# One encoder block on eight cores: each 2 MiB pair of weight pieces loaded by two transfers of 64 partitions instead of one of 128

## The chip, the cores and the metric

The kernel runs on the eight cores of one Trainium2 chip. Every core holds 64 of the 512 tokens, reads all weights of the block from memory (HBM) and writes its own 64 rows of the output; nothing passes between cores. The metric is device time in microseconds (us) of the slowest core, median of several runs.

## What is computed

One transformer-like block with three parallel mixers and a feed-forward layer, all in float32. Cut to what matters here:

```
h = rms_norm(x);  z = h @ w_in                      # 1024 -> 5376 columns
oa = window_attention(q, k, v, bias, sinks);        ya = oa @ w_branch_a
ox = memory_attention(qx, mem @ w_mem_kv);          yx = ox @ w_branch_x
op = multiscale_pool(pin) (windows 2, 4, 8, 16);    yp = op @ w_branch_p
x  = x + rms_norm((g0*ya + g1*yx + g2*yp) @ w_out)  # g = sigmoid of z's last 3072 columns
h  = rms_norm(x)
x  = x + rms_norm((silu(h @ w_gate) * (h @ w_up)) @ w_down)   # d_ff = 2816
```

With 64 tokens a core does few multiplications for each weight, and the weights are most of what it reads: some 73 MB of float32 on every core.

## The kernel before, in words

**Pieces.** The host cuts the weights into 70 pieces of 128 partitions by 2048 floats (8 KiB a partition, 1 MiB a piece) in the order in which TensorE uses them. SBUF has 16 slots of one piece each (`slots`); piece p lives in slot p mod 16.

**Pairs.** Pieces 2 to 57 go in pairs: the host lays the two pieces of a pair side by side, so that a partition's 16 KiB lie together in memory, and one transfer of 128 partitions by 4096 floats (2 MiB) fills two neighbouring slots. There are 28 pairs. The two pieces ahead of them and nine behind them are loaded by themselves, and the last three pieces in 2, 2 and 5 parts.

```python
RUNS = [(p, 1) for p in range(PAIRED[0])]
RUNS += [(p, GROUP) for p in PAIRED[::GROUP]]
RUNS += [(p, 1) for p in range(RUNS[-1][0] + GROUP, WHOLE)]
```

**Loads.** SyncE (SP) issues all loads in this order from `load_run`, on one DMA queue (q1 in the profile). Ahead of a load into a used slot it waits for `piece_used`, which TensorE counts up once with the last matmul of every piece; the first seven pairs need no such wait. Between the first pairs SP also issues the loads of `mem_rows` (1 MiB) and `map_w` (256 KiB).

**Arrival.** A transfer adds 16 to the semaphore of the first slot that it fills, `slot_in[at]`. TensorE waits in `arrived(p)` for the count that `ARRIVAL` names, 16 for each load that the slot has had so far, and then multiplies from the slot: `wide`, `narrow`, `both_rows`, `mk_piece`, `mv_piece` (their matmuls stand on L534, L547, L588 and L597 of the profile) and, for the down projection, `down` (L748).

**The end.** When the result is ready, SP stores its first 512 columns from partitions 0 to 63 of `x_own` (L244), and ScalarE its last 512 from partitions 64 to 127 (L377, on a queue of its own, q10). Each store is 64 partitions by 2 KiB, 128 KiB.

Of the kernel before, what the change touches and what calls it, by code (L numbers as in the profile page):

```python
# [15 lines left out]
P = 128  # L16
# [22 lines left out]
SLOTS = 16  # L39
# [14 lines left out]
RUNS = [(p, 1) for p in range(PAIRED[0])]  # L54
RUNS += [(p, GROUP) for p in PAIRED[::GROUP]]
RUNS += [(p, 1) for p in range(RUNS[-1][0] + GROUP, WHOLE)]
ARRIVAL = {}
for first, n in RUNS:
    rounds = 1 + sum(f % SLOTS == first % SLOTS for f, _ in RUNS if f < first)
    assert first % SLOTS + n <= SLOTS  # L60
    ARRIVAL |= {first + i: (first % SLOTS, 16 * rounds) for i in range(n)}

# [17 lines left out]
def encoder_chunk(nc, x, mem, weights, row, w_map, out):  # L82
    base = 16512
    at = [base]
    place = {}

    def sb(name, shape, offset=None):
        size = 4 * int(np.prod(shape[1:]))
        if offset is None:
            offset = at[0]  # L90
            at[0] += (size + 31) // 32 * 32
        place[name] = offset
        return nc.alloc_sbuf_tensor_at(name, shape, F32, offset=offset)

    slots = sb("slots", [P, SLOTS, PIECE])
# [50 lines left out]
    with ExitStack() as ctx:  # L146
# [3 lines left out]
        def sem(name):  # L150
            return ctx.enter_context(nc.semaphore(name))
# [8 lines left out]
        slot_in = [sem(f"slot_in{i}") for i in range(SLOTS)]  # L160
# [60 lines left out]
        @block.sync  # L221
        def _(sp):
            def load_run(first, n):
                if first + n > SLOTS:
                    sp.wait_ge(piece_used, first + n - SLOTS)
                at = first % SLOTS
                rows = weights[P * first:P * (first + n), :].rearrange("(p n) c -> p (n c)", n=n)
                sp.dma_start(slots[:, at:at + n, :].rearrange("p n c -> p (n c)"), rows).then_inc(slot_in[at], 16)

            sp.dma_start(x_in_rows[:, :], x).then_inc(x_in, 16)  # L230
            for first, n in RUNS:
                load_run(first, n)
                if first <= 2 < first + n:
                    sp.dma_start(mem_rows[:, :, :], mem.rearrange("(p m) d -> p m d", m=MT)).then_inc(mem_in, 16)
                if first <= 4 < first + n:
                    sp.dma_start(map_w[:, :, :], w_map.rearrange("p (g d) -> p g d", g=POOL_GROUPS)).then_inc(map_in, 16)
            for p in PARTS:
                sp.wait_ge(piece_used, p - SLOTS + 1)
                for i in range(len(PARTS[p]) - 1):
                    cols = slice(PARTS[p][i], PARTS[p][i + 1])  # L240
                    sp.dma_start(raw[p % SLOTS][:, cols], weights[P * p:P * p + P, cols]).then_inc(part_in[p, i], 16)  # L241

            sp.wait_ge(result_ready, 1)
            sp.dma_start(out[:, 0:512], x_own[0:CHUNK, :]).then_inc(stored, 16)  # L244
            sp.wait_ge(stored, 32)
# [626 lines left out]
```

## Time and profile before

| | |
|---|---|
| median of 3 runs | 237.6 us (237.06 to 237.67) |
| the profiled execution's own time | 237.64 us |
| its span on the slowest core (core 4) | 235.8 us |
| spans of the eight cores | 232.8 to 235.8 us |
| mean granted TensorE clock, cores 0 to 3 and 4 to 7 | 0.954 and 0.892 |
| TensorE (PE) busy | 204.4 us, 87% |
| read from memory by a core | 75.30 MB, 320 GB/s over the span |

The profile follows one execution on the slowest core. The time is 1.8 us more than the span, which runs from the first to the last instruction. The weights' queue moves 75.42 MB; the 28 pairs are 28 times 2048 KB of them. "DMA share" is the mean busy share of the core's 16 DMA engines; a packet is one contiguous run that one engine moves, here mostly one partition's row, or the small write with which an engine reports that its share has landed.

### The profile page before, as it was taken

What the parts mean: (1) busy time and instruction counts of PE and PEld (TensorE: products, weight loads), DVE (VectorE), ACT (ScalarE), POOL (GpSimd) and SP (SyncE); (2) the same over time, 40 slices, a digit from 0 to 9 for tenths busy, and PEclk for the clock granted to TensorE, in tenths of its full rate; (3) what the DMA queues carried; (4) which work ended last, traced back from release to release, by engine and by line L of the source; (5) the groups of instructions that cost most, each with busy time, mean ns of one, the idle gap of its engine ahead of it and who ended that gap; (6) DMA issues with size and microseconds to landing.
All of it is one profiled execution on the core that took longest, in us unless ns stands there. A gap on an engine that the chain in (4) does not pass through costs nothing.

```text
span 235.8 us, 2988 instructions; the slowest of 8 cores (232.8 to 235.8 us)
## 1 busy us (share of the span) xinstructions
PE 204.4 (87%) x1319; PEld 117.0 (50%) x1319; DVE 29.7 (13%) x65; ACT 33.6 (14%) x83; POOL 7.7 (3%) x24
## 2 busy tenths in 40 slices
PE   3989999999999999998669599998769879777772
PEld 1468955887453363332122156554445446556551
DVE  0520044013300200001230210000000000000003
ACT  3401401001611222110000101411111111200001
POOL 1100124000000000000000000000000000000000
PEclk9999999999999999999956959888888888888886
DMA  7999999999999999999999999999999999999951
GB/s 207 303 303 347 325 322 347 350 333 331 339 353 331 350 334 336 325 328 342 353 336 334 350 349 336 335 342 339 342 350 345 340 327 357 329 342 309 323 157 44
DMA packets 7518, 75.74 MB, mean 321 GB/s; under 512 B 849, under 2 KB 1105, under 8 KB 2385
## 3 DMA queue, kind: packets, MB, share of 16 engines
q1 hardware_dynamic: 7424, 75.42, 95.4%
q8 instruction: 10, 0.16, 0.3%
q10 hardware_dynamic: 82, 0.14, 0.2%
q14 instruction: 2, 0.02, 0.0%
HBM read 75.30 MB, written 0.26 MB: 320 GB/s over the span
## 4 chain that ended last, share of the span: by engine, by line
PE 51%; DMA 43%; DVE 3%; SPq 1%; ACT 0%; issue 0%; POOL 0%; DVEq 0%
DMA slots<-in_weights 41%; PE z L534 20%; PE u L588 6%; PE s L597 6%; PE z L547 6%; PE t L579 2%; PE s L641 2%; PE u L616 1%; DMA row_in<-in_row 1%; PE s L748 1%; SPq L241 1%; PE t L609 1%; PE u L710 1%; PE s L624 1%; PE s L668 1%; DVE x_own L494 1%
## 5 line engine op out<-in xcount | busy, mean ns | idle before, releaser
L534 PE MATMUL z<-slots,hT 128*64 128x256 f32 x352 | 49.5, 444 | 7.9 <-DMA slots<-in_weights 7.3
L534 PEld LDWEIGHTS z<-slots,hT 128*64 128x64 f32 x352 | 28.0, 158 | 26.0 <-DMA slots<-in_weights 9.0
L534 PE MATMUL z<-slots,xT 128*64 128x512 f32 (+1 forms) x160 | 32.6, 554 | 0.0
L748 PE MATMUL s<-slots,fT 128*64 128x128 f32 (+1 forms) x176 | 21.9, 376 | 6.6 <-DMA slots<-in_weights 6.6
L748 PEld LDWEIGHTS s<-slots,fT 128*64 128x64 f32 x176 | 13.9, 154 | 13.2 <-issue 7.3
L534 PEld LDWEIGHTS z<-slots,xT 128*64 128x64 f32 x160 | 10.9, 137 | 17.3 <-issue 16.1
L588 PE MATMUL u<-memT,slots 128*128 128x256 f32 x64 | 14.2, 381 | 0.0
L597 PE MATMUL s<-slots,memT 128*128 128x512 f32 x32 | 14.2, 595 | 0.0
L547 PE MATMUL z<-slots,xT 128*128 128x256 f32 x48 | 13.3, 444 | 0.8 <-DVE xT L383 0.8
L588 PEld LDWEIGHTS u<-memT,slots 128*128 128x128 f32 x64 | 12.0, 190 | 2.4 <-issue 0.8
L297 ACT ACTIVATE z_rows<-z,x_rstd 128x256 f32<-128x256 f32 x11 | 5.2, 474 | 54.2 <-PE z L534 47.2
L547 PEld LDWEIGHTS z<-slots,xT 128*128 128x128 f32 x48 | 10.8, 229 | 3.1 <-DVE xT L383 1.2
L514 DVE TENSOR_TENSOR fT<-silu_gate,t 128x128 f32<-128x128 f32 x11 | 3.2, 287 | 60.6 <-ACT silu_gate L359 60.6
L534 PE MATMUL z<-slots,mergedT 128*64 128x512 f32 x32 | 9.6, 766 | 0.8 <-DVE mergedT L489 0.8
L748 PE MATMUL z<-slots,fT 128*64 128x128 f32 x88 | 10.0, 305 | 0.0
L597 PEld LDWEIGHTS s<-slots,memT 128*128 128x128 f32 x32 | 5.9, 190 | 7.1 <-issue 7.1
L579 PE MATMUL t<-ident,z_rows 128*128 128x128 f32 x33 | 7.4, 311 | 0.0
L534 PE MATMUL z<-slots,oaT 128*64 128x512 f32 x32 | 7.0, 592 | 0.0
L579 PEld LDWEIGHTS t<-ident,z_rows 128*128 128x128 f32 x33 | 3.7, 146 | 6.4 <-issue 6.1
L748 PEld LDWEIGHTS z<-slots,fT 128*64 128x64 f32 x88 | 6.9, 157 | 0.0
L534 PE MATMUL z<-slots,opT 128*64 128x512 f32 x16 | 4.6, 701 | 2.0 <-DMA slots<-in_weights 2.0
L534 PEld LDWEIGHTS z<-slots,mergedT 128*64 128x64 f32 x32 | 2.7, 174 | 7.2 <-issue 6.0
(142 smaller groups left out, 127.3 us busy)
## 6 DMA issues: line engine op xcount, KB each, us to landing
slots<-in_weights SPq DMA_DIRECT2D x28, 2048.0 KB, 38.2
slots<-in_weights SPq DMA_DIRECT2D x11, 1024.0 KB, 42.9
slots<-in_weights SPq DMA_DIRECT2D x4, 512.0 KB, 29.9
mem_rows<-in_mem SPq DMA_DIRECT2D x1, 1024.0 KB, 17.9
slots<-in_weights SPq DMA_DIRECT2D x3, 256.0 KB, 25.6
x_in_rows<-in_x SPq DMA_DIRECT2D x1, 560.0 KB, 4.2
map_w<-in_w_map SPq DMA_DIRECT2D x1, 256.0 KB, 25.0
slots<-in_weights SPq DMA_DIRECT2D x2, 128.0 KB, 19.2
```

Source lines behind the costliest of these rows:

```text
L241: sp.dma_start(raw[p % SLOTS][:, cols], weights[P * p:P * p + P, cols]).then_inc(part_in[p, i], 16)
L297: act.activation(rows_of(name)[:, 0:cols], z_of(name)[:, 0:cols], ACT.Copy, scale=scale).then_inc(z_copied, 1)
L494: return dve.scalar_tensor_tensor(out=x_own[:, :], in0=y_rows[:, :], scalar=stats[rstd][:, 0:1], in1=x_own[:, :], op0=ALU.mult, op1=ALU.add)
L514: dve.tensor_tensor(fT[:, 2 * i:2 * i + 2, :], silu_gate[i % 2][:, :, :], up, ALU.mult).then_inc(f_ready, 1)
L534: ins = pe.matmul(dst[CHUNK * b:CHUNK * b + CHUNK, :], rows, w[:, at + size * b:at + size * b + size], start=first, stop=last)
L547: ins = pe.matmul(z_of(name)[:, 0:256], xT[:, k, :], w[:, 256 * k:256 * k + 256], start=(k == 0), stop=(k == KT - 1))
L579: ins = pe.transpose(t_of(name)[:, P * j:P * j + P], rows[:, P * j:P * j + P], ident[:, :])
L588: ins = pe.matmul(u[:, h // 2, N_MEM * (h % 2):N_MEM * (h % 2) + N_MEM], w[:, at:at + P], memT[:, k, :], start=(k == 0), stop=(k == KT - 1))
L597: ins = pe.matmul(s[:, m, :], memT[:, k, P * m:P * m + P], w[:, at:at + 512], start=(k == 0), stop=(k == KT - 1))
L609: pe.matmul(t[0][half, 0:SINKS], ones[:, :], row_in[:, 0:SINKS], start=True, stop=True)
L641: ins = pe.matmul(s[CHUNK * h:CHUNK * h + CHUNK, g // 16, cols], hot[:, TAPS * g:TAPS * g + CHUNK], taps[:, :, PAIRS * h:PAIRS * h + PAIRS ...
L748: ins = pe.matmul(down_bank(lo, hi)[CHUNK * b:CHUNK * b + CHUNK, :], fT[:, j, :], w[:, at + apart * b:at + apart * b + hi - lo], start=(j ...
```

## The change

Each pair is now loaded by two transfers, one of partitions 0 to 63 and one of partitions 64 to 127, each of 64 rows of 16 KiB (1 MiB). Both add 16 to the pair's semaphore, so a slot's count grows by 32 with each pair, and TensorE waits for both halves as it waited for the whole. Single pieces and the parts are loaded as before. Layout, slots, and the order of the pieces stay.

```diff
 for first, n in RUNS:
-    rounds = 1 + sum(f % SLOTS == first % SLOTS for f, _ in RUNS if f < first)
+    loads = n + sum(m for f, m in RUNS if f < first and f % SLOTS == first % SLOTS)
     assert first % SLOTS + n <= SLOTS
-    ARRIVAL |= {first + i: (first % SLOTS, 16 * rounds) for i in range(n)}
+    ARRIVAL |= {first + i: (first % SLOTS, 16 * loads) for i in range(n)}
...
                 rows = weights[P * first:P * (first + n), :].rearrange("(p n) c -> p (n c)", n=n)
-                sp.dma_start(slots[:, at:at + n, :].rearrange("p n c -> p (n c)"), rows).then_inc(slot_in[at], 16)
+                dst = slots[:, at:at + n, :].rearrange("p n c -> p (n c)")
+
+                for lo in range(0, P, P // n):
+                    sp.dma_start(dst[lo:lo + P // n, :], rows[lo:lo + P // n, :]).then_inc(slot_in[at], 16)
```

SP's instructions at the start of the program, before the change (line, what is moved, partitions by floats, how many in a row):

```order
L230 DMA x_in_rows<-in_x 128x1120
L228 DMA slots<-in_weights 128x2048 x2
L228 DMA slots<-in_weights 128x4096
L234 DMA mem_rows<-in_mem 128x2048
L228 DMA slots<-in_weights 128x4096
L236 DMA map_w<-in_w_map 128x512
L228 DMA slots<-in_weights 128x4096 x26
```

The same stretch of SP with the change:

```order
L233 DMA x_in_rows<-in_x 128x1120
L231 DMA slots<-in_weights 128x2048 x2
L231 DMA slots<-in_weights 64x4096 x2
L237 DMA mem_rows<-in_mem 128x2048
L231 DMA slots<-in_weights 64x4096 x2
L239 DMA map_w<-in_w_map 128x512
L231 DMA slots<-in_weights 64x4096 x52
```

The 28 transfers of 128x4096 have become 56 of 64x4096 in the same places; `mem_rows` now has one more issue ahead of it and `map_w` two. The other engines' instructions and their order are the same.

## Rows read from the trace of the kernel before

**Rows 1.** The page: engines, then 40 slices of the span (tenths busy, GB/s).

```profile
PE 204.4 (87%) x1319; PEld 117.0 (50%) x1319; DVE 29.7 (13%) x65; ACT 33.6 (14%) x83; POOL 7.7 (3%) x24
...
DMA  7999999999999999999999999999999999999951
GB/s 207 303 303 347 325 322 347 350 333 331 339 353 331 350 334 336 325 328 342 353 336 334 350 349 336 335 342 339 342 350 345 340 327 357 329 342 309 323 157 44
```

**Rows 2.** DMA from 12.1 to 190.8 us: packets, MB, share of 16 engines.

```profile
DMA packets 4387, 60.43 MB, mean 338 GB/s; under 512 B 480, under 2 KB 480, under 8 KB 608
...
q1 hardware_dynamic: 4377, 60.28, 99.5%
```

**Rows 3.** The chain that ended last: by engine, then its long transfers (start, us).

```profile
PE 51%; DMA 43%; DVE 3%; SPq 1%; ACT 0%; issue 0%; POOL 0%; DVEq 0%
...
89.34 27.14 DMA slots<-in_weights
...
149.32 41.43 DMA slots<-in_weights
...
197.70 29.22 DMA slots<-in_weights
```

**Rows 4.** PE's waits for weights: total us, times, longest.

```profile
PE z L534 <- DMA slots<-in_weights: 10.3, 8, 2.0
PE s L748 <- DMA slots<-in_weights: 6.6, 8, 1.5
```

**Rows 5.** The page, DMA issues: how many, KB each, median us to landing.

```profile
slots<-in_weights SPq DMA_DIRECT2D x28, 2048.0 KB, 38.2
...
result<-x_own SPq DMA_DIRECT2D x1, 128.0 KB, 2.4
result<-x_own ACTq DMA_DIRECT2D x1, 128.0 KB, 2.7
```

**Rows 6.** SP's waits, 12 to 190 us: total us, times, longest.

```profile
SPq L228 <- PE z L534: 133.7, 27, 13.2
SPq L228 <- PE z L547: 11.6, 1, 11.6
SPq L228 <- PE u L588: 8.5, 1, 8.5
SPq L228 <- PE s L597: 8.4, 1, 8.4
```

**Rows 7.** The weights' issues on SP: ns min/median/max, first and last start us.

```profile
L228 SPq DMA_DIRECT2D slots<-in_weights x39: 327/328/13468, 1.2 to 175.9; - x39
L241 SPq DMA_DIRECT2D slots<-in_weights x9: 1003/2625/7532, 189.5 to 214.2; - x9
```

**Rows 8.** DMA from 233.85 to 234.5 us: SP's store, out of partitions 0 to 63.

```profile
DMA packets 63, 0.13 MB, mean 195 GB/s; under 512 B 1, under 2 KB 1, under 8 KB 63
...
q1 hardware_dynamic: 62, 0.12, 92.7%
```

**Rows 9.** DMA from 234.55 to 235.1 us: ScalarE's store, partitions 64 to 127.

```profile
DMA packets 96, 0.13 MB, mean 242 GB/s; under 512 B 31, under 2 KB 31, under 8 KB 96
...
q10 hardware_dynamic: 79, 0.13, 61.8%
```

**Rows 10.** DMA from 222 to 230 us, 40 slices of 0.2 us: engines' busy tenths.

```profile
DMA  9999899999797999684484654554333321110000
```

**Rows 11.** DMA from 234.91 to 235.4 us: the last reports of landing.

```profile
DMA packets 13, 0.00 MB, mean 8 GB/s; under 512 B 11, under 2 KB 11, under 8 KB 13
...
q10 hardware_dynamic: 13, 0.00, 3.4%
```

## The prediction, made before the changed kernel ran

> **What bounds the kernel now.** I read the page's slices first, then the DMA view of the stretch in which the pairs are loaded, then the chain, the waits of TensorE and of SP, and last the two stores, because they are the only transfers of 64 partitions in this trace. The slices [rows 1] show 16 DMA engines that are never idle from the second slice to the last two, at an almost level rate. Between 12.1 us and 190.8 us, where nearly all pairs land, the core takes in 60.43 MB at 338 GB/s, and its weights' queue keeps the engines 99.5% busy [rows 2]: 21.1 GB/s for each of 16 engines. TensorE is close behind with 204.4 us busy [rows 1]. The chain that ended last is shared between the two, PE 51% and DMA 43%, and from 89 us on three long transfers of 27.14, 41.43 and 29.22 us carry it [rows 3]. TensorE itself waits for weights 10.3 + 6.6 = 16.9 us in all [rows 4]. So the loads have no slack to give: a slower stream of weights moves the end by nearly as much as it loses, while a faster one gains at most about those 16.9 us before TensorE's own work is the bound.
>
> **The amount at stake.** The 28 pairs are 28 x 2048 KB [rows 5], that is 28 x 2.097 = 58.72 MB. At 338 GB/s they take 173.7 us, 6.20 us a pair. Every per cent of that rate is worth 1.7 us.
>
> **What the change adds, piece by piece.**
>
> Issues on SP: 28 more. An issue that isn't held takes 0.328 us [rows 7], so 28 x 0.328 = 9.2 us. SP waits 133.7 + 11.6 + 8.5 + 8.4 = 162 us for slots in the same stretch [rows 6], and a pair is issued 38.2 us before it lands [rows 5]; the issues lie in that waiting. If that cover were gone, each pair would be 0.33 us late, 9.2 us in all. At the start the loads of `mem_rows` and `map_w` slip by one and two issues, with as much cover. I cost this at nothing.
>
> A held issue: the nine part loads take up to 7.5 us each to issue, and one issue of L228 took 13.5 us [rows 7]. SP then stands still because the queue takes no more. The DMA engines are busy all the while [rows 1], so a full queue costs nothing; twice as many transfers may fill it with half the bytes. Today 38.2 us at 338 GB/s are 12.9 MB ahead of the engines; half of that is still some 19 us of work. Nothing else is queued behind SP that is needed earlier, so again nothing.
>
> Reports of landing: each transfer ends with a small write from each of 16 engines (480 packets under 512 B in the stretch, 30 transfers of 16 [rows 2]), so every engine has 28 more. The last 13 packets of the run, 11 of them such reports, take 3.4% of 16 x 0.49 us = 0.27 us, at most 21 ns each [rows 11]: 28 x 21 ns = 0.6 us for the run as an upper bound, nearer 0.3 us when the two larger packets among them are taken off.
>
> Rate while a half is written: this is the term that decides. The 16 engines now work together on 64 partitions, then on the other 64. The trace has no load of that kind. Its nearest rows are the two stores of 64 partitions by 2 KiB, and they disagree. SP's store, out of partitions 0 to 63, has 62 packets that keep the engines busy 92.7% of 0.65 us: 0.927 x 16 x 0.65 / 62 = 155 ns for 2048 bytes, 13.2 GB/s an engine, 211 GB/s for 16 [rows 8]. ScalarE's store, out of partitions 64 to 127 and right behind it, has some 63 data packets in 61.8% of 16 x 0.55 us: 86 ns each, 23.7 GB/s an engine, 380 GB/s for 16 [rows 9]. The first looks like 16 engines that get in each other's way at 64 partitions; the second, which was issued beside it, may have had its data read ahead while the first was still going out. These are stores and not loads, and each lasts only four packets an engine; they are still the only rows with this shape.
>
> The Trainium skill speaks against this change: "SBUF — State Buffer", section "Door 1: The DMA port swizzle", says that partitions 0 to 63 reach only 8 of the 16 ports, and gives 196 GB/s for them at 1 MiB against 328 GB/s for all 128; by 196 GB/s the sum would be an estimated 299.6 us for the pairs and a time of about 364 us. By that rule the two halves of a pair serialise at half the ports, as "DMA: Bandwidth & Descriptors", section "Rules for kernel authors", also says. The first store agrees with it (211 GB/s) and the second doesn't (380 GB/s).
>
> So I take the two ends as follows. If all 16 engines are always in the same half, a pair takes 2.097 / 211 = 9.94 us, 3.74 us more than now; 28 pairs cost 104.6 us. If the halves never meet, because one of two engines that would share a way is always in the other half, a pair takes 6.20 us and the change costs nothing. What stands between is the share c of the time in which the sharing engines are in the same half: the cost is c x 104.6 us.
>
> The choice of c: all engines take the transfers in one order from one queue, so they enter the first half together, and only what drift they already have keeps them apart. At the end of the weights the engines fall idle one after another, from about 225 to 229 us [rows 10]: after the whole run the 16 of them are spread over some 4 us. Two of 16 are then on average a third of that apart, 1.3 us, and less earlier, about half as much over the run's mean. A half takes 3.1 us at today's pace. So c lies between 1 - 1.3 / 3.1 = 0.58 and 1 - 0.65 / 3.1 = 0.79. A pair counts as landed only when the last engine has written its share, so the engines that are least apart set the pace, which draws c upward. I take 0.75: 0.75 x 104.6 = 78.5 us.
>
> **The sum.** Against the profiled execution's 237.64 us (the median of the runs is 237.6): 237.64 + 78.5 + 0.3 = 316.4 us. What follows the last weight, some 6 us, stays. The time that TensorE waited for weights already (16.9 us) isn't to be used up, since the DMA engines were never idle and the stream itself gets longer.
>
> **The rivals.**
>
> Full lockstep, c from 0.9 to 1: for it speaks the common queue, against it the 4 us of spread [rows 10]. It costs 94 to 104.6 us: 332 to 342 us. This is the pages' rule above, priced from the first store.
>
> Mostly apart, c from 0.1 to 0.6: engines drift in every stretch, and whoever is ahead of its neighbour enters the other half first and stays ahead. It costs 10 to 63 us: 248 to 300 us, for c = 0.3 269 us. That the present spread is as large as a half speaks for it; that the slowest engine counts speaks against it.
>
> No change: the write side of a load isn't what makes the first store slow, and the 338 GB/s hold. Left are at most 0.6 us of reports: 237.6 to 238.2 us. The second store's 380 GB/s, more than the loads need, speaks for it.
>
> Faster: an engine moves 21.1 GB/s in the stretch but 23.7 GB/s in the second store [rows 2, 9], so something on the reading side holds the loads back, presumably 16 engines that read in rows 16 KiB long at one fixed distance, beside seven other cores. With 64 rows a transfer an engine has four rows instead of eight, and other addresses are read at the same time. At 380 GB/s the pairs would take 154.5 us, 19 us less, of which TensorE can use 16.9: 221 us at the best; with 345 GB/s, the level that several slices reach [rows 1], 170.2 us and so 3.5 us less, 234 us. It decides from a rate of 340 GB/s on, where 0.3% of the time is gained. No row shows such a gain from shorter transfers.
>
> **How the numbers follow.** A measurement of this kernel can tell about 0.3%, 0.7 us, from no change. Chances: c from 0.6 to 0.9, time 300 to 332 us, 0.36, the likeliest, with 316 us as its middle; full lockstep 332 to 343 us, 0.14; mostly apart 247 to 300 us, 0.30; no change 0.11; faster 0.08; beyond all of it 0.01. Slower is thus 0.81, same 0.11, faster 0.08. The range from 247 to 343 us takes in the three slow cases and leaves out about 0.2. The likeliest case's own range is 300 to 332 us.
>
> **What would show it.** Right: the stretch of the pairs at 225 to 270 GB/s with the engines still 99% busy; the queue's busy time the same per cent with the same bytes, so longer packets; a pair landing every 8 to 9.5 us; the chain three quarters or more DMA; TensorE's waits for weights near 80 to 95 us over many pairs; 80 instead of 52 issues on q1 and 448 packets more, all of them under 512 B. Wrong: 338 GB/s in the same stretch (the halves don't get in each other's way); engines that are idle in mid-run (the queue or SP, not the engines, would be the cause); or a rate over 340 GB/s with TensorE waiting less than 16.9 us.

## The result, and the profile after

The changed kernel took 336.67 us (median of 6 runs, 335.71 to 339.61) where the kernel before took 237.63 us beside it (6 runs, 236.58 to 238.39): 1.420 times as long, with a 95% interval of 1.416 to 1.4235. The loss is 99.0 us. Runs come in a fast and a slow state, and the times of the experiments below are of fast runs: one of three with the middle cut, one of two with every second pair halved, three of four with four pairs halved, and all runs of the others. The profiled execution took 337.75 us, its span on core 5, the slowest, 336.0 us.

The page after, engines and 40 slices, as in [rows 1]:

```profile
PE 237.2 (71%) x1319; PEld 125.3 (37%) x1319; DVE 29.8 (9%) x65; ACT 33.6 (10%) x83; POOL 7.7 (2%) x24
...
DMA  7999999999999999999999999999999999999991
GB/s 195 260 232 215 193 217 218 209 215 218 218 213 217 215 215 215 218 217 209 218 218 213 213 215 218 214 220 220 218 217 217 218 218 215 244 373 323 332 346 42
DMA packets 7967, 75.75 MB, mean 225 GB/s; under 512 B 1297, under 2 KB 1553, under 8 KB 2833
```

The DMA engines are as busy as before, but a slice moves some 215 GB/s instead of 335. The four slices ahead of the last, in which the single pieces and the parts are loaded by all 128 partitions at a time, are back above 320 GB/s. So the same engines in the same run are slow while halves are loaded and quick behind them.

The DMA view from 20 to 285 us, where the halves are loaded, answers to [rows 2]:

```profile
DMA packets 4555, 57.27 MB, mean 216 GB/s; under 512 B 883, under 2 KB 883, under 8 KB 1011
...
q1 hardware_dynamic: 4545, 57.12, 100.8%
```

216 GB/s with 16 engines that are busy all the time: 13.5 GB/s an engine instead of 21.1. A pair takes 2.097 MB / 216 GB/s = 9.71 us instead of 6.20, so 28 pairs lose 98.1 us, which is the whole loss but for 1 or 2 us.

The waits of TensorE, as in [rows 4] (total us, times, longest):

```profile
PE z L537 <- DMA slots<-in_weights: 74.4, 21, 4.6
PE s L751 <- DMA slots<-in_weights: 6.6, 6, 1.5
...
PE z L550 <- DMA slots<-in_weights: 1.4, 1, 1.4
```

82.4 us instead of 16.9, nearly all of the difference ahead of matmuls that read halved pairs. Two rows of the chain after show one of these waits and the matmuls behind it (start, us, what), and the chain's line by engine is to be compared with [rows 3]:

```profile
PE 51%; DMA 22%; another core or an unknown queue 19%; SPq 4%; DVE 2%; issue 1%; ACT 0%; POOL 0%; DVEq 0%
...
221.95 3.81 another core or an unknown queue
...
225.80 6.07 PE z L537 x32
```

The same stretch in TensorE's timeline names what ended the wait, in brackets with the idle time:

```profile
225.80 6.07 PE L537 MATMUL z<-slots,hT 128*64 128x256 f32 x32 [3.85 <-DMA slots<-in_weights]
```

So what the chain calls an unknown queue is a load of a pair. The same holds for the chain's other pieces of that name that last 2 us or more: each lies ahead of matmuls of L537 that the timeline shows waiting for a load. The 19% are, nearly all, loads under another name.

Stages after (us, busy times, granted TensorE clock, DMA share, GB/s):

```profile
19.00:293.20 274.20, 191.18 (x957) 94.31 (x956) 22.52 (x46) 24.48 (x63) 6.03 (x13) 0.80 1.01 216
293.20:330.00 36.80, 29.98 (x310) 21.25 (x312) 0.86 (x3) 3.50 (x9) 0.00 (x0) 0.92 0.94 324
```

TensorE's busy time rose from 204.4 to 237.2 us with the same 1319 instructions, at a mean granted clock of 0.80 in the long stretch, in which 22 of its waits are for weights. That is no cause: the DMA engines were busy all through this stretch, and TensorE still waited 82 us for them.

### The profile page after: what moved, and what is told of

It is laid out like the page before. It is cut to its first block, busy times and chain, and to the rows that moved or that the text cites. A ratio compares the mean times of both kernels' runs of the same rounds, so it can differ in the third digit from the quotient of the medians.

```text
span 336.0 us, 3016 instructions; the slowest of 8 cores (327.3 to 336.0 us)
## 1 busy us (share of the span) xinstructions
PE 237.2 (71%) x1319; PEld 125.3 (37%) x1319; DVE 29.8 (9%) x65; ACT 33.6 (10%) x83; POOL 7.7 (2%) x24
## 2 busy tenths in 40 slices
DMA packets 7967, 75.75 MB, mean 225 GB/s; under 512 B 1297, under 2 KB 1553, under 8 KB 2833
## 3 DMA queue, kind: packets, MB, share of 16 engines
q1 hardware_dynamic: 7872, 75.42, 97.6%
## 4 chain that ended last, share of the span: by engine, by line
PE 51%; DMA 22%; another core or an unknown queue 19%; SPq 4%; DVE 2%; issue 1%; ACT 0%; POOL 0%; DVEq 0%
PE z L537 37%; DMA slots<-in_weights 22%; PE u L591 5%; PE s L600 4%; PE t L582 2%; SPq L244 2%; SPq L231 1%; PE s L751 1%; PE u L713 1%; PE s L671 1%; DVE x_own L497 0%; PE u L681 0%; PE s L690 0%; PE u L781 0%
## 5 line engine op out<-in xcount | busy, mean ns | idle before, releaser
L537 PE MATMUL z<-slots,hT 128*64 128x256 f32 x352 | 61.4, 525 | 32.2 <-DMA slots<-in_weights 31.6
L537 PE MATMUL z<-slots,xT 128*64 128x512 f32 (+1 forms) x160 | 45.6, 719 | 22.3 <-DMA slots<-in_weights 22.3
L537 PEld LDWEIGHTS z<-slots,hT 128*64 128x64 f32 x352 | 33.8, 192 | 57.2 <-DMA slots<-in_weights 33.8
L537 PEld LDWEIGHTS z<-slots,xT 128*64 128x64 f32 x160 | 12.8, 168 | 48.3 <-DMA slots<-in_weights 27.4
L751 PE MATMUL s<-slots,fT 128*64 128x128 f32 (+1 forms) x176 | 18.7, 331 | 6.8 <-DMA slots<-in_weights 6.6
L537 PE MATMUL z<-slots,oaT 128*64 128x512 f32 x32 | 11.1, 843 | 8.8 <-DMA slots<-in_weights 8.8
L537 PE MATMUL z<-slots,mergedT 128*64 128x512 f32 x32 | 11.5, 884 | 5.1 <-DMA slots<-in_weights 4.3
L537 PEld LDWEIGHTS z<-slots,oaT 128*64 128x64 f32 x32 | 3.0, 192 | 16.7 <-DMA slots<-in_weights 10.6
L537 PE MATMUL z<-slots,opT 128*64 128x512 f32 x16 | 6.4, 938 | 3.6 <-DMA slots<-in_weights 3.6
L537 PE MATMUL z<-slots,oxT 128*64 128x512 f32 x16 | 6.1, 910 | 3.8 <-DMA slots<-in_weights 3.8
L537 PEld LDWEIGHTS z<-slots,mergedT 128*64 128x64 f32 x32 | 3.0, 198 | 12.5 <-DMA slots<-in_weights 5.8
```

The source lines that it names most:

```text
L537: ins = pe.matmul(dst[CHUNK * b:CHUNK * b + CHUNK, :], rows, w[:, at + size * b:at + size * b + size], start=first, stop=last)
L751: ins = pe.matmul(down_bank(lo, hi)[CHUNK * b:CHUNK * b + CHUNK, :], fT[:, j, :], w[:, at + apart * b:at + apart * b + hi - lo], start=(j ...
```

## The experiments

Four theories stood at the start, named as in the expectations: A, the 64 partitions of a half are reached over half of the ways and the engines share them as long as they are in the same half; B, the cost comes with the number or size of the transfers; C, the rate goes with the number of partitions in a transfer; D (later R), the reading side. Times are beside runs of the kernel before on the same chip, 236.3 to 237.3 us. Where a pair comes in three or four transfers, `ARRIVAL` counts them; where rows lie in another order in memory, the host lays them so. The diffs leave both out.

**Cut by columns.** Both transfers have all 128 partitions and half of the columns.

```diff
-                for lo in range(0, P, P // n):
-                    sp.dma_start(dst[lo:lo + P // n, :], rows[lo:lo + P // n, :]).then_inc(slot_in[at], 16)
+                for lo in range(0, PIECE * n, PIECE):
+                    sp.dma_start(dst[:, lo:lo + PIECE], rows[:, lo:lo + PIECE]).then_inc(slot_in[at], 16)
```

> Each pair by two transfers of 1 MiB as in the changed kernel, but cut by columns: all 128 partitions, 8 KiB of each. Theory A (the 64 partitions of a half are reached over half of the ways, and the 16 engines, in step, share them two by two): nothing is shared, the time is that of the kernel before, 237 to 240 us. Theory B (the cost comes with the number or the size of the transfers: 56 of 1 MiB instead of 28 of 2 MiB): as slow as the changed kernel, about 337 us. Theory C (a transfer's rate goes with the number of its partitions): 237 to 240 us.

237.86 us, 1.0058 times the kernel before (1.0031 to 1.0085). DMA from 60 to 200 us:

```profile
DMA packets 6530, 47.62 MB, mean 340 GB/s; under 512 B 722, under 2 KB 722, under 8 KB 722
```

56 transfers of 1 MiB with 8 KiB rows cost 0.7 to 2.0 us, not 99. B falls: neither the issues nor the reports nor the size of a transfer is the cause.

**Quarters of 32 partitions.**

```diff
-                for lo in range(0, P, P // n):
-                    sp.dma_start(dst[lo:lo + P // n, :], rows[lo:lo + P // n, :]).then_inc(slot_in[at], 16)
+                size = P // 4 if n == 2 else P
+                for lo in range(0, P, size):
+                    sp.dma_start(dst[lo:lo + size, :], rows[lo:lo + size, :]).then_inc(slot_in[at], 16)
```

> Each pair by four transfers of 32 partitions (512 KiB). Theory A: each quarter lies in one group of 64 and has the same half of the ways, so the same 9.7 us a pair: 335 to 345 us. Theory B, a cost for each added transfer: three times the loss of the changed kernel, about 535 us. Theory C, a rate that goes with the partitions: 19 us a pair, about 600 us.

334.94 us (1.414, 1.4062 to 1.4218), as slow as halves and no slower. C falls, and B once more: twice the transfers and half the partitions in each change nothing. DMA from 60 to 200 us:

```profile
DMA packets 2773, 30.29 MB, mean 216 GB/s; under 512 B 924, under 2 KB 924, under 8 KB 924
...
q1 hardware_dynamic: 2769, 30.23, 100.8%
```

**Even and odd partitions.** Again 64 partitions by 16 KiB in each transfer, but every second one.

```diff
-                for lo in range(0, P, P // n):
-                    sp.dma_start(dst[lo:lo + P // n, :], rows[lo:lo + P // n, :]).then_inc(slot_in[at], 16)
+                for lo in range(n):
+                    sp.dma_start(dst[lo::n, :], rows[lo::n, :]).then_inc(slot_in[at], 16)
```

> Each pair by two transfers of 64 partitions, the even ones and the odd ones: every transfer now reaches partitions of both groups, 0 to 63 and 64 to 127. If it is the group of 64 that counts, as the middle transfer suggests, the time is that of the kernel before, 237 to 245 us. If smaller groups of partitions count, so that two engines meet in one of them also here (engine n has partitions 8n, 8n+2, 8n+4, 8n+6, and those 32 apart belong together), it is as slow as the changed kernel, 330 to 340 us. Theory C (rate by the number of partitions) gives 337 us too.

236.93 us, 0.9983 times the kernel before (0.9955 to 1.001): the whole loss is gone with the same count, size and number of rows. DMA from 60 to 200 us:

```profile
DMA packets 3936, 48.08 MB, mean 343 GB/s; under 512 B 732, under 2 KB 732, under 8 KB 732
...
q1 hardware_dynamic: 3928, 47.97, 99.7%
```

This cut changes both which partitions a transfer writes and which rows of memory it reads. The next two take these apart by another order of the rows in memory.

**Read every second row, write a half.**

```diff
-                for lo in range(0, P, P // n):
-                    sp.dma_start(dst[lo:lo + P // n, :], rows[lo:lo + P // n, :]).then_inc(slot_in[at], 16)
+                for lo in range(n):
+                    half = slice(lo * P // n, (lo + 1) * P // n)
+                    sp.dma_start(dst[half, :], rows[lo::n, :]).then_inc(slot_in[at], 16)
```

> Memory and partitions taken apart: the rows of each pair lie in another order in memory, so that a half transfer reads every second row of the pair's 2 MiB (as the even and odd transfers did) and writes partitions 0 to 63 or 64 to 127 (as the changed kernel does). Theory W (the writing side: which partitions a transfer reaches): as slow as the changed kernel, 330 to 342 us. Theory R (the reading side: which rows of memory the 16 engines read at a time): 236 to 240 us.

335.84 us (1.4218, 1.4152 to 1.4285).

**Read a half, write every second partition.**

```diff
-                    sp.dma_start(dst[half, :], rows[lo::n, :]).then_inc(slot_in[at], 16)
+                    sp.dma_start(dst[lo::n, :], rows[half, :]).then_inc(slot_in[at], 16)
```

> The converse: a half transfer reads one MiB that lies together (as in the changed kernel) and writes every second partition. Theory W: 236 to 240 us. Theory R: 330 to 342 us.

236.18 us (1.0006, 0.9968 to 1.0044). DMA from 60 to 200 us, first of the run that reads every second row, then of the run that writes every second partition:

```profile
DMA packets 2300, 30.16 MB, mean 215 GB/s; under 512 B 459, under 2 KB 459, under 8 KB 459
```

```profile
DMA packets 3939, 47.95 MB, mean 343 GB/s; under 512 B 734, under 2 KB 734, under 8 KB 734
```

What is read makes no difference and what is written makes all of it. R falls, W holds.

**Every second partition inside a half.** Four transfers of 32 partitions.

```diff
-                for lo in range(0, P, P // n):
-                    sp.dma_start(dst[lo:lo + P // n, :], rows[lo:lo + P // n, :]).then_inc(slot_in[at], 16)
+                for part in [slice(g + i, g + 64, 2) for g in (0, 64) for i in (0, 1)] if n == 2 else [slice(0, P)]:
+                    sp.dma_start(dst[part, :], rows[part, :]).then_inc(slot_in[at], 16)
```

> Each pair by four transfers of 32 partitions: the even ones of 0 to 63, the odd ones of 0 to 63, then the same of 64 to 127. If it is the group of 64 partitions that counts, every transfer lies in one group: 330 to 342 us. If transfers over neighbouring partitions were the slow ones, every second partition helps here too: 236 to 245 us. Theory R gives no clear number, since each transfer reads every second row of one MiB.

335.74 us (1.4214, 1.4151 to 1.4277). Neighbouring partitions aren't the trouble; the group of 0 to 63 or 64 to 127 is.

```profile
DMA packets 2773, 30.29 MB, mean 216 GB/s; under 512 B 924, under 2 KB 924, under 8 KB 924
...
q1 hardware_dynamic: 2769, 30.23, 100.9%
```

**The middle.** Partitions 32 to 95 together, then the two outer quarters.

```diff
-                for lo in range(0, P, P // n):
-                    sp.dma_start(dst[lo:lo + P // n, :], rows[lo:lo + P // n, :]).then_inc(slot_in[at], 16)
+                for lo, hi in ((32, 96), (0, 32), (96, P)) if n == 2 else ((0, P),):
+                    sp.dma_start(dst[lo:hi, :], rows[lo:hi, :]).then_inc(slot_in[at], 16)
```

> Each pair by three transfers: partitions 32 to 95 (1 MiB, 64 partitions), then 0 to 31, then 96 to 127 (512 KiB each). Theory A, if the ways belong to partitions 0 to 63 and 64 to 127: the middle transfer touches both groups and runs at the full rate (3.1 us), the two others at half of it (2.43 us each), 8.0 us a pair instead of 6.2: about 288 us. Theory B: more transfers than in the changed kernel, 337 us or more. Theory C: 64 partitions at half the rate, 32 at a quarter, 14.6 us a pair: about 470 us. Theory D (the reading side: rows of 1 MiB lie together instead of 2 MiB): no better than the changed kernel, 337 us or more.

310.88 us, between A's 288 us and the 337 us of B and D. DMA from 14 to 42 us, where the first pairs land (beside `mem_rows` and `map_w`), and then from 60 to 200 us:

```profile
DMA packets 817, 7.67 MB, mean 274 GB/s; under 512 B 173, under 2 KB 173, under 8 KB 301
```

```profile
DMA packets 2881, 34.29 MB, mean 245 GB/s; under 512 B 787, under 2 KB 787, under 8 KB 787
```

A's 8.0 us a pair would be 262 GB/s. The early stretch isn't far from it, the later one is worse, and from 200 to 250 us it is 225 GB/s. If the middle transfer were as slow as the outer ones, the rate would be some 216 GB/s from the start; so a transfer that reaches both groups does help, but less and less as the run goes on.

**Engines out of step.** If engines only got in each other's way while they are in the same half, half of them could be moved into the other half. Ahead of the first pair four transfers of 8 partitions by 16 KiB each are added, whose data isn't used.

```diff
             for first, n in RUNS:
+                if first == PAIRED[0]:
+                    spare = weights[0:64, :].rearrange("(p n) c -> p (n c)", n=2)
+                    for i in range(4):
+                        at = 14 - 2 * (i // 4)
+                        dst = slots[i % 4:32:4, at:at + 2, :].rearrange("p n c -> p (n c)")
+                        sp.dma_start(dst, spare[i % 4:32:4, :]).then_inc(pad_in, 16)
+                if first == 14:
+                    sp.wait_ge(pad_in, 16 * 4)
                 load_run(first, n)
```

> The changed kernel, and ahead of the first pair four small transfers of 8 partitions by 16 KiB (128 KiB each, into slots that are filled later; their data isn't used). Each of them should occupy 8 of the 16 engines, which so fall behind the other 8 by four rows of 16 KiB, a half transfer. Theory A with engines that otherwise keep in step: the two engines of a couple are now always in opposite halves and share nothing, 6.2 us a pair again: 240 to 250 us in all. If the 8 delayed engines are not one of each couple, nothing changes: about 340 us. Theories B, C and D: 337 us and the 2 to 3 us of the added loads, about 340 us.

347.55 us (1.4682, 1.4651 to 1.4712): slower by another 11 us, and no quicker in the stretch. DMA from 332 to 342 us, 40 slices of 0.25 us (busy tenths, GB/s), and from 100 to 300 us:

```profile
DMA  7899899999999989989776655555210000000000
GB/s 213 279 344 311 344 385 393 418 459 328 361 361 418 352 303 361 365 328 328 250 283 254 238 201 197 197 193 184 86 49 4 0 0 0 0 0 0 0 0 0
```

```profile
DMA packets 3324, 43.33 MB, mean 217 GB/s; under 512 B 656, under 2 KB 656, under 8 KB 656
```

The step of five tenths at the end of the first shows the two groups: one half of the engines is done while the other still has more than a microsecond to go. That they were apart in the stretch too is shown by the times at which the trace has the reports of landing, one from each engine for each half. In the changed kernel the 32 reports of the pair that lands at 157.8 us come as 16 and 16 (150.2 to 152.9 and 155.1 to 157.8 us). Here those of the same pair come as 8, 16 and 8 (155.9 to 157.6, 160.7 to 163.1 and 166.1 to 167.9 us): eight engines are a whole half behind the other eight, and pairs later in the stretch look the same. They were apart, and the rate stayed at 217 GB/s.

Part of the 11 us is the added half MiB, 2.4 us at this rate. Another part is a slow start: from 15 to 45 us the core takes in 5.06 MB at 169 GB/s, where the changed kernel takes in 6.42 MB at 214 GB/s, a difference of 6.3 us at the later rate. Why it starts so slowly stays open, as does the rest.

Eight delayed engines could be whole couples that share a way, so one engine and four were tried next, with transfers of one and of four partitions. The diff is against the run with eight; for four engines `i:16:4` stands for `i:4:4`:

```diff
-                        dst = slots[i % 4:32:4, at:at + 2, :].rearrange("p n c -> p (n c)")
-                        sp.dma_start(dst, spare[i % 4:32:4, :]).then_inc(pad_in, 16)
+                        dst = slots[i:4:4, 14:16, :].rearrange("p n c -> p (n c)")
+                        sp.dma_start(dst, spare[i:4:4, :]).then_inc(pad_in, 16)
```

> As the run with 8 delayed engines, but the four added transfers have one partition of 16 KiB each (64 KiB in all, not used), so that a single engine falls a half transfer behind. Theory A1 (the engines share the ways in fixed couples, each with one partner; the 8 delayed engines were four whole couples): one couple is taken apart, its two engines run at nearly twice the pace until the queue has nothing more for them and then idle; the share of busy engines in mid-run falls from 99% or more to about 94%, the time stays at 337 to 342 us, because the seven other couples set it. Theory A2 (a single limit of some 216 GB/s for all 16 engines while they load by half transfers, whatever the half): the share stays at 99% or more, the time at 337 to 342 us.

> As before with transfers of four partitions, so that four engines fall a half transfer behind. Theory A1: if the four belong to four couples, eight engines run ahead and idle, share about 75 to 82%; if they are two whole couples, nothing changes, 99% or more. Theory A2: 99% or more. Time 337 to 345 us by all of them.

One run each: 336.79 us and 346.5 us. DMA from 100 to 200 us with one delayed engine, and then with four:

```profile
DMA packets 1663, 21.82 MB, mean 218 GB/s; under 512 B 331, under 2 KB 331, under 8 KB 331
...
q1 hardware_dynamic: 1661, 21.79, 101.0%
```

```profile
DMA packets 1645, 21.56 MB, mean 216 GB/s; under 512 B 329, under 2 KB 329, under 8 KB 329
...
q1 hardware_dynamic: 1643, 21.53, 100.5%
```

The reports of one pair come as 15, 16 and 1 with one delayed engine (147.2 to 149.9, 152.0 to 155.2 and 160.0 us), and as 12, 16 and 4 with four (156.6 to 158.7, 161.3 to 163.6 and 166.2 to 166.9 us), so the delays lasted. No engine runs ahead and idles, with one delayed or with four. A1, fixed couples, falls; A2 holds as far as these runs go: while halves are loaded there are some 216 GB/s for all 16 engines, whichever of the halves each is in.

**Only some pairs halved.** Every second pair first, then four of 28, for which `split` is `first in (10, 24, 38, 52)`.

```diff
+    split = first in PAIRED and first % 4 == 2
+    SPLIT[first] = 2 if split else 1
...
-                for lo in range(0, P, P // n):
-                    sp.dma_start(dst[lo:lo + P // n, :], rows[lo:lo + P // n, :]).then_inc(slot_in[at], 16)
+                size = P // SPLIT[first]
+                for lo in range(0, P, size):
+                    sp.dma_start(dst[lo:lo + size, :], rows[lo:lo + size, :]).then_inc(slot_in[at], 16)
```

> Every second pair by two half transfers, the others whole. If the loss belongs to each split pair (3.5 us), 14 of 28 cost half of the 99 us: about 287 us. If engines need a run of half transfers to fall into step, or the whole pairs between pull them apart again, it is less: 255 to 275 us.

> Four pairs of the 28 (the 5th, 12th, 19th and 26th, six whole ones between) are loaded by half transfers, the others whole. Theory S1 (a split pair costs its own 3.5 us and nothing else): 237 + 14 = 251 us. Theory S2 (a split pair slows the whole ones next to it too, as in the run with every second pair split, where 14 split pairs cost some 87 us, 6.2 us each): 255 to 265 us. Theory S3 (once the engines have fallen out of step they stay slow): 290 to 325 us.

Every second pair: 317.39 us, 80 us more than the kernel before, most of what all 28 cost. Four pairs: 259.75 us (259.21 to 261.35; 1.1001 times, 1.0941 to 1.1062), 23 to 24 us more. Both are 5.7 to 5.9 us for each halved pair instead of 3.5, so S2's time came, and not those of S1 and S3. DMA of the run with four, from 20 to 200 us in slices of 4.5 us:

```profile
GB/s 348 334 332 357 284 215 197 411 357 313 353 335 346 335 306 211 200 291 419 342 317 331 353 335 335 204 229 186 320 402 331 306 330 353 324 346 204 215 197 299
```

Each halved pair makes a dip of about three slices, to some 190 to 230 GB/s, 13 us, though a pair at 216 GB/s takes 9.7; then the rate is back, and above 400 GB/s for a slice after three of the four dips. So on this core, the slowest, whole pairs that are in flight beside a halved one are slowed with it.

The cores differ, though. With four pairs halved the spans of the profiled execution are 247.6 to 257.4 us, with every second pair halved those of the 317.39 us run 270.7 to 315.1 us; before the change they were 232.8 to 235.8 us. The profiled execution with every second pair halved took 331.18 us. Its core 7 ended at 281.6 us and its core 1 at 329.0 us; GB/s from 30 to 230 us in slices of 5 us, first of core 7, then of core 1:

```profile
GB/s 229 220 288 305 213 242 347 216 216 367 213 213 367 213 223 331 249 216 285 292 213 256 324 216 226 351 213 216 356 220 218 321 272 223 288 308 213 259 334 226
```

```profile
GB/s 233 226 252 311 190 210 324 190 200 233 262 213 200 216 246 203 184 223 236 200 184 246 216 210 210 239 210 200 220 223 220 216 220 223 213 220 220 224 218 220
```

On core 7 the low rate comes and goes with the halved pairs, and its 47 us more than in the profile before (234.2 us) are 3.4 us for each of the 14: S1's price. There the 16 reports of a whole pair come close together, for one of them from 159.0 to 162.5 us. On core 1 those of a whole pair come from 159.4 to 183.5 us: its engines have drifted so far apart that some are in a halved pair while others are in the whole ones beside it, and the rate stays near 220 GB/s. So drift between engines doesn't give time back here; it goes with a halved pair slowing more of its neighbours. What drives the engines of some cores apart isn't shown.

## Why the prediction was right or wrong, point by point

**The bound: right.** The loads had no slack. The engines were busy in the stretch all the time at a lower rate, and the stretch's loss of 98.1 us came through to the end.

**Issues, held issues and reports, costed at nothing or 0.3 us: right.** The weights' queue has 448 packets more on the page (7872 against 7424), and as many more are under 512 B (1297 against 849). The run with even and odd partitions has the same 56 transfers and 7872 packets and took 0.9983 times the time of the kernel before; the run cut by columns, with shorter rows, cost 0.7 to 2.0 us. SP's median issue got longer, as the page of SP's rows after shows against [rows 7] (ns min/median/max):

```profile
L231 SPq DMA_DIRECT2D slots<-in_weights x67: 327/582/9571, 1.2 to 282.1; - x67
```

and it didn't matter, because the engines never ran dry.

**The rate of a half: right, and taken from the right store.** 211 GB/s was worked out from SP's store [rows 8], 216 GB/s was measured. That a store of four packets an engine came within 3% of a stream of loads was promised by no row, and is partly luck. ScalarE's store [rows 9], at 380 GB/s, pointed the wrong way; that its data had been read ahead was only argued and stays so. The Trainium skill, "SBUF — State Buffer", section "Door 1: The DMA port swizzle", gives 8 of 16 ports for partitions 0 to 63 and as many for 0 to 31, and an asymptote of about 218 GB/s for both; the halves (216), the quarters (216) and the even partitions (343) agree with that. The 196 GB/s at 1 MiB, from which the prediction's estimate of 364 us came, is lower than what the stream of halves reached. On the same page of the Trainium skill, the section "Can I just issue two DMAs to hit both halves?" says that the only way to hit all ports is one transfer spanning all 128 partitions; the transfers of every second partition, at 343 GB/s, show that 64 partitions spread over both groups are enough for the full rate. The prediction's other citation, the Trainium skill, "DMA: Bandwidth & Descriptors", section "Rules for kernel authors", gives the shared 16 engines as the reason why two halves serialise; half the ports is the rule of "Door 1".

**The choice of c: wrong, and the term that was mis-sized.** The prediction took c = 0.75, 78.5 us, from the drift of the engines. The pairs lost 98.1 of the 104.6 us, c = 0.94; the forecast of 316 us was 20 us short, outside the likeliest case's own range of 300 to 332 us, and what came was the time of the rival of full lockstep, 332 to 342 us. But the reason that it gave, engines in step, isn't the cause either: with 8, 4 or 1 of 16 engines a half transfer behind, the rate stayed at 216 to 218 GB/s. The drift was there: in the changed kernel the 16 reports of a half come over 2.4 to 3.0 us of the 4.9 us that a half takes. It gave nothing back, so there was no share c to be estimated; the store's rate held for the whole stretch.

**What would show it: right in part.** Busy share, packets and TensorE's waits (82.4 us, forecast 80 to 95) came as written. The rate, 216 GB/s, was below the 225 to 270, and a pair took 9.7 us, just past the 8 to 9.5; both follow from c. The chain was to be three quarters or more DMA and shows 22%, or 41% with the unknown queue: TensorE's matmuls take part in it between two waits, and the chain goes through them.

**The rivals.** No change and faster fell with the rate. The mostly-apart case fell with the time, and its reason, that engines in opposite halves don't hinder each other, with the delayed engines.

What stays open: why engines that are in the other half, and even a single one, are as slow as the rest. That the shared paths are held up by transfers that wait for one group would fit this, the whole pairs slowed beside halved ones, and the middle cut that gets worse with time; it is argued, not shown. The Trainium skill, "DMA: Bandwidth & Descriptors", section "Back-pressure in remote DMA", says of transfers between cores that a saturated SBUF port clogs the path for other engines that share it; no run here shows that for loads from memory.

## What to carry to other kernels

Cut a load so that each transfer still reaches partitions of both groups, 0 to 63 and 64 to 127: by columns (1.006 times the time) or by even and odd partitions (no difference measured), not at partition 64 (1.42 times), where the loads have no slack. A few loads of one group in a stream can cost more than their own time, on the slowest core here 5.7 to 5.9 us for 2 MiB instead of 3.5, since what is in flight beside them slows too. And when one row gives a resource's rate, a discount for chance offsets needs a row of its own.

## What the runs showed that had not been expected

The low rate doesn't depend on engines being in the same half: 217 GB/s with 8 of 16 engines a half behind, 218 with one. Halving every second pair cost 80 us of the 99 that halving all of them cost, but on one core of the profiled execution, whose engines stayed in step, 47 us. No cut beat the kernel before: the best, 0.9983 times its time (0.9955 to 1.001), can't be told from it.
